# Seven projection units spread over the twelve steps of a chunk loop, and two conditioning quads moved with them

### What is the reference?

```python
mods = einsum('bd,lde->lbe', silu(c), ada_w) + ada_b      # shift, scale, gate of every sub-layer
h = rms_norm(x, norm_w[i, 0]) * (1 + sc_m) + sh_m
z, xbc, dt_raw, q, k, v = split(h @ w_in)                 # z: 1536 columns
...
lmat = where(tri, exp(where(tri, diff, 0.0)), 0.0)        # diff = acs[l] - acs[s]
cb = einsum('bclgn,bcsgn->bclsg', cc, bc)
y_diag = einsum('bclsg,bclsgr,bcsgrp->bclgrp', cb, lmat, xdt)
...
y_off = einsum('bclgn,bcgrpn,bclgr->bclgrp', cc, h_in, exp(acs))
...
y = y.reshape(bsz, s, SSD_INNER) * silu(z)
```

### Which lines change?

The z units 5 to 11 move from steps 0 to 6 of the loop to steps 0, 1, 2, 4, 6, 8 and 10, on TensorE, ScalarE and VectorE alike. The quads 9 and 10 move from steps 1 and 3 to steps 3 and 5, and their turns from steps 2 and 4 to steps 4 and 6. The instructions themselves and the order of the load queue stay as they were.

```diff
--- before.py
+++ after.py
@@ -437,6 +437,7 @@
         block_dst = lambda t, u: t.rearrange("p n (q c) -> p c q n", c=BASE)[:, 4 * (u % 4):4 * (u % 4) + 4]
         block_src = lambda bank: bank[:, :].rearrange("p (c q n) -> p c q n", c=4, q=4)[:, :, :, 0:NS]
         Z_WITH = {(0, 0): 7, (0, 1): 8, (0, 2): 9, (1, 0): 10}
+        Z_STEPS = (0, 1, 2, 4, 6, 8, 10)
         row_half = lambda c: slice(c % 2 * GC, c % 2 * GC + GC)
         DIFF_ON_DVE = (2, 5, 8, 11)
         SCAN = [(c, g) for c in range(SEQ // GC) for g in range(GH // 4)]
@@ -934,12 +935,12 @@
                 for n in range(12):
                     if n < 11:
                         decay_rows(n + 1)
-                    if n < 7:
-                        project("z0", some=(5 + n,))
-                    if n in (1, 3):
-                        ada_quad(9 + n // 2)
-                    elif n in (2, 4):
-                        ada_turn(8 + n // 2)
+                    if n in Z_STEPS:
+                        project("z0", some=(5 + Z_STEPS.index(n),))
+                    if n in (3, 5):
+                        ada_quad(8 + n // 2)
+                    elif n in (4, 6):
+                        ada_turn(7 + n // 2)
                     if n:
                         ssd_outputs(n - 1)
                 ssd_outputs(11)
@@ -1548,10 +1549,10 @@
                     act.wait_ge(d_shifted, shifted)
                     act.activation(flat(lmat[:, n % 2]), flat(lmat[:, n % 2]), ACT.Exp,
                                    scale=1.0 if n in DIFF_ON_DVE else -1.0).then_inc(d_decay, 1)
-                    if n < 7:
-                        stream("z0", copy_z, some=(5 + n,))
-                    if n in (1, 3):
-                        ada_copy(9 + n // 2)
+                    if n in Z_STEPS:
+                        stream("z0", copy_z, some=(5 + Z_STEPS.index(n),))
+                    if n in (3, 5):
+                        ada_copy(8 + n // 2)
                 silu_z()
                 for g in range(SSD_G):
                     act.wait_ge(d_gated, g + 1)
@@ -2123,8 +2124,8 @@
                 for b in range(NB):
                     link(dve.tensor_tensor(cb[:, b], cb[:, b], bc(one(C("triu")), P, SSD_G, P), ALU.mult))
                 for n in range(12):
-                    if n < 7:
-                        stream("z0", some=(5 + n,))
+                    if n in Z_STEPS:
+                        stream("z0", some=(5 + Z_STEPS.index(n),))
                     if n + 1 in DIFF_ON_DVE:
                         diff(n + 1)
                     weights(n)
```

### What does the profiler show before the change?

One profiled execution on the slowest core, in us unless ns is written; L12 is line 12 of the kernel. 1 busy time (PEld: TensorE's weight loads), 2 busy tenths in 40 slices (PEclk: granted clock), 3 DMA queues, 4 the chain that ended last, 5 costly groups with the idle time before them and its releaser, 6 DMA issues.

```text
span 1022.2 us, 24671 instructions
## 1 busy us (share of the span) xinstructions
PE 972.6 (95%) x8661; PEld 898.4 (88%) x8661; DVE 779.0 (76%) x1648; ACT 615.5 (60%) x1394; POOL 16.8 (2%) x18
## 2 busy tenths in 40 slices
PE   4999989899999999999999999999989999999997
PEld 4999978777899999888999989889877889999786
DVE  1688556677788888888888888877769988888855
ACT  2666666674776666447666685663454476666444
POOL 0000000000000000000000000112000000000000
PEclk8999999989999999999999999899999999999999
DMA  9867683537656666884576654133126756656562
GB/s 350 300 180 241 237 329 127 208 139 251 242 193 185 185 183 181 295 303 119 175 243 219 202 187 120 61 104 105 44 78 215 278 172 184 182 178 180 180 191 98
DMA packets 55829, 195.29 MB, mean 191 GB/s; under 512 B 6179, under 2 KB 8355, under 8 KB 55628
## 3 DMA queue, kind: packets, MB, share of 16 engines
q1 hardware_dynamic: 55756, 194.30, 57.9%
HBM read 193.20 MB, written 1.07 MB: 190 GB/s over the span
## 4 chain that ended last, share of the span: by engine, by line
PE 84%; DVE 10%; ACT 3%; issue 2%; DMA 1%; SPq 1%; DVEq 0%; ACTq 0%
PE proj L575 57%; PE acc L575 25%; DVE w_lo L1744 2%; DMA ada_long<-in_ada_stream 1%; DVE ada_sum L1759 1%; ACT w_hi L1287 1%; PE acc L842 1%; DVE yn L1915 0%; DVE y_mix L2145 0%; DVE x L1922 0%; DVE conv L1820 0%; DVE state L2304 0%; DVE ada_pairs L1759 0%; SPq L465 0%; DVE a_lo L2154 0%
## 5 line engine op out<-in xcount | busy, mean ns | idle before, releaser
L1744 DVE TENSOR_TENSOR w_lo<-raw,w_hi 128x512 fp32r<-128x512 f32 x522 | 355.9, 688 | 74.1 <-ACT w_hi L1287 71.9
L1287 ACT ACTIVATE w_hi<-raw 128x512 fp32r<-128x512 f32 x522 | 323.3, 624 | 130.2 <-PE acc L575 104.4
L575 PE MATMUL proj<-h_hi,w_hi 128*128 128x256 f32 x1384 | 396.1, 286 | 3.9 <-DVE conv L1820 1.4
L575 PE MATMUL proj<-h_lo,w_hi 128*128 128x256 f32 x1384 | 393.0, 284 | 0.0
L575 PE MATMUL proj<-h_hi,w_lo 128*128 128x256 f32 x1384 | 393.0, 284 | 0.0
L575 PEld LDWEIGHTS proj<-h_hi,w_hi 128*128 128x128 f32 x1384 | 266.9, 193 | 7.6 <-issue 2.2
L575 PEld LDWEIGHTS proj<-h_lo,w_hi 128*128 128x128 f32 x1384 | 267.1, 193 | 0.0
L575 PEld LDWEIGHTS proj<-h_hi,w_lo 128*128 128x128 f32 x1384 | 267.0, 193 | 0.0
L575 PE MATMUL acc<-w_hi,a_hi 128*128 128x512 f32 x304 | 121.8, 401 | 5.0 <-DVE w_lo L1744 1.9
L575 PE MATMUL acc<-w_lo,a_hi 128*128 128x512 f32 x304 | 118.7, 390 | 0.0
L575 PE MATMUL acc<-w_hi,a_lo 128*128 128x512 f32 x304 | 118.5, 390 | 0.0
(11 more groups left out here) (335 smaller groups left out, 1207.1 us busy)
## 6 DMA issues: line engine op xcount, KB each, us to landing
raw<-in_w_stream SPq DMA_DIRECT2D x264, 512.0 KB, 3.6
ada_long<-in_ada_stream SPq DMA_DIRECT2D x40, 512.0 KB, 7.3
ada_first<-in_ada_stream SPq DMA_DIRECT2D x24, 512.0 KB, 5.0
ada_out<-in_ada_stream SPq DMA_DIRECT2D x12, 512.0 KB, 4.6
ada_mid<-in_ada_stream SPq DMA_DIRECT2D x8, 512.0 KB, 6.9
ada_ssd<-in_ada_stream SPq DMA_DIRECT2D x8, 512.0 KB, 5.0
ada_ssd<-in_ada_stream SPq DMA_DIRECT2D x8, 256.0 KB, 12.4
bias<-bias_scratch SPq DMA_DIRECT2D x2, 1024.0 KB, 6.2
```

Of the source, the lines that this page charges most:

```text
L575: return pe.matmul(out, a, b, start=start, stop=stop, skip_group_check=True)
L1287: act.activation(hi, src, ACT.Copy).then_inc(w_rounded, 1)
L1744: dve.tensor_tensor(lo, src, hi.bitcast(F32), ALU.subtract).then_inc(w_split, 1)
```

### What were the times without the change?

| | |
|---|---|
| median of three runs | 1025.42 us (1023.19 to 1026.86) |
| the profiled execution's own time | 1024.0 us |
| its span in the profile | 1022.2 us |
| mean granted TensorE clock | 0.985 of full speed |
| TensorE matmul, busy | 972.6 us, 95% of the span |
| VectorE, busy | 779.0 us, 76% |
| ScalarE, busy | 615.5 us, 60% |
| DMA | 195.29 MB, mean 191 GB/s |

### What happened to the run time?

Run time went up by 1.2%.

| | kernel before | changed kernel |
|---|---|---|
| median | 1025.42 us (1023.19 to 1026.86) | 1038.35 us (1037.34 to 1039.59) |
| ratio, 95% interval | | 1.0123 [1.0097, 1.0149] |
| span in the profile | 1022.2 us | 1036.6 us |
| mean granted clock | 0.985 | 0.981 |
| TensorE matmul, busy | 972.6 us | 976.0 us |

What follows compares the result with a forecast made beforehand. TensorE bounds steps carrying z units; in steps 7 to 11 it waits for ScalarE and VectorE. Some 7 us idle less 1 gained is plus 6; with 1 to 3 for the clock, plus 8: 1033.0 us, range 1028.0 to 1038.0.

Steps and rivals of the forecast that it cites:

- The load: Quad 10's tiles wait for quad 9, ending 5.1 us later; unit 10 lands near 190.2, step 4's weights near 194.
- The idle time of TensorE in step 5: TensorE, with nothing but quad 10 in step 5, wants step 4's weights at 187: some 7 us idle.
- the late load: Loads behind the moved quad 9: some 7 us of TensorE idle in step 5, plus 1 to 3 us for the clock.
- The spacing: Z units spread over the loop: a z step and a light one take 7.6 us already, so about 1 us gained.
- The clock's term: Behind the long idle stretch the clock falls, and z unit 9 (3.1 us at full clock) pays 1 to 3 us.
- second term: The spread of the z units in the loop, by itself worth a gain of only about 1 us.
- The strongest way to the other side: Loads hide, clock holds in the broken-up light steps, loop saves 2 us: 1023.5 us; faster given 0.05.

### Why the prediction named the right cause and came out too low

The forecast was 1033.0 us, 8 us more than before; measured were 1038.35 us, 12.9 more. The main cause is the place of quad 9. Its slots are those that quad 10's tiles are loaded into, and the load queue issues in program order, so when the quad moved from step 1 to step 3 the four tiles and z unit 10 behind them were issued 5.1 us later. With the whole change the kernel was 1.23% slower; with quad 9 alone put back into step 1, 0.31%.

The smaller sums below are of one stage: from the issue of quad 9's tiles to the issue of the next conditioning tiles behind the gating. It took 70.90 us before and 82.63 in the changed kernel, so 11.7 us of the loss lie in it. With quad 9 alone put back it took 75.43 us: its place costs 7.2 us, and the rest, mainly the spacing of the z units, 4.5.

**The load.** The forecast had unit 10 land near 190.2 us, 5.1 us later than before, and step 4's weights ready near 194. The trace has 190.6 and 194.4, with 1.1 us of later start in both, so unit 10 came 4.4 us later and not 5.1. This part held.

**The idle time of TensorE in step 5.** It was put at some 7 us. It came as 3.47 us of waiting for quad 10's own tiles, a quad slowed to 3.33 from 1.95 us by the lower clock, and 1.60 us of waiting for the weights: 6.45 us together. That quad 10 would wait for its tiles as well was not seen; it changed little, since both waits run side by side. It did mean that reordering the queue so that unit 10 came early gave back only 3.0 us in the stage. With the 1 to 3 us for the clock behind the wait, the forecast had some 9 us for the late load; the 7.2 us above stand in their place.

**The spacing: the step that failed.** The forecast said that a z step and a light one take 7.6 us together already, so the spread alone would save about 1 us. With quad 9 back in its place the spread kernel was 0.31% slower [0.11%, 0.51%], and the stage 4.5 us longer, where the forecast had 1 us less. The pair itself was right: in that kernel two pairs took 7.62 and 7.61 us, at full clock. Wrong was that this price would hold to the end. TensorE waited 1.85 and 1.49 us in the light steps, the clock fell to 1.2 GHz, and what ran in it was z unit 11, now in step 10: 4.51 us in place of 3.07. It waited 3.08 us more, the clock fell again, and the first accumulation took 4.76 us in place of 3.03. With matmuls of no use in the gaps of that kernel the granted clock stayed at full and the stage took 71.45 us, 4.0 less.

That does not make the spacing neutral at equal clock. The kernel before has its own low stretch, 202.3 to 212.5 us, and it isn't free: three blocks of matmuls in it (2.75, 1.96 and 2.69 us) are in its chain of waits. In the spread kernel with quad 9 back the clock was low for as long, some 10 us, and TensorE was busy for 64.18 us in place of 63.88; it was idle for 11.25 in place of 7.02. What the kernel before would take with its own gaps filled wasn't tried.

**The clock's term.** It was put at 1 to 3 us, for z unit 9 behind the long wait. In the changed kernel four stretches of the loop and what follows it ran low, and z unit 9 (4.57 us), z unit 10 (4.71 us) and the first accumulation (4.52 us in place of 3.03) all lay in them. With its gaps filled by matmuls of no use, as long as the gaps, the changed kernel's stage took 76.49 us, 6.1 less, at unchanged waits for loads. 4.0 of these 6.1 us came back with quad 9 in its place as well and so go with the spacing; the 2.1 left for the late load are what the forecast allowed. The Trainium skill, "TensorE: Matmul & The Clock Gate", section "HAM oscillation — how this bites in real kernels", tells of a kernel whose bursts of matmuls each start slow behind a wait for a DMA; the trace agrees for quad 10 (3.33 us, its window from 190 to 192 us at 0.50), and shows the same behind waits for VectorE.

**The sum.** Of the stage's 11.7 us, quad 9's place costs 76.49 - 71.45 = 5.0 us with the clock held at full, the spacing 71.45 - 70.90 = 0.6 us against a kernel before that has its own low stretch, and the clock in the gaps 82.63 - 76.49 = 6.1 us. Told by what was moved, it is 7.2 us for the late load, forecast 9, and 4.5 for the spacing, forecast a gain of 1: two errors of opposite sign, so by luck the total came out nearer than its second term. The strongest way to the other side, loads early enough to hide and a clock that holds in the broken-up steps, met neither condition: the changed kernel shows the wait of 7.66 us on ScalarE, and the clock fell even where the loads were early.

What stays open: behind the stage, in code that no kernel here changed, the profiled executions took 801.9 us before, 803.5 to 804.0 with the loop changed and 806.7 to 807.1 with the filling. So of the clock's 6.1 us in the stage the whole kernel showed about 3. The low clock lasted longer there in the filled kernels, 20.4 to 20.6 us in place of 6.8 in the changed kernel; why it did, and whether that is all of the 3 us, is not known. The medians separate the small terms less well than the stage does, and the stage is one execution of each kernel: how it varies from one to the next wasn't measured.

The Trainium skill, "Perfetto Trace Analysis", section "Optimization Strategy", says that interleaving regimes with different busy engines may improve performance. Here TensorE's z units were interleaved with steps bound by the other engines, and no gain was measured: 1.0031 [1.0011, 1.0051] with the loads early, 1.0016 [0.9999, 1.0033] with the clock held up as well.

### What carries over to other kernels?

Before an instruction is moved, look for what it frees: here a block of 1.95 us held the slots that the next loads of an in-order queue stood waiting for, and when it ended 5.1 us later, all loads behind it were issued 5.1 us later. And when a long matmul block is broken up by waits, price it at the clock that the waits leave, not at the one of the unbroken block: here idle times of 1.85 and 1.49 us cost another 1.4 us in the z unit behind them.

### What did the runs show of the hardware?

- During or soon after idle times of 1.5 to 3.5 us between bursts of matmuls the granted clock fell to 0.50 and stayed there while TensorE was busy again: in the changed kernel 206 to 208 us is fully busy at 0.50, and in the kernel before the clock stayed low from 202.3 to 212.5 us. A z unit of 24 matmuls took 3.08 us at full clock and 4.5 to 4.7 us when the clock was low for most of it.
- A matmul of the identity with 256 columns of plain float32 is two instructions and takes 0.45 us (26 instructions, 13 matmuls, in 5.88 us), against 0.13 us for one of the rounded operands of a z unit (24 in 3.08 us).
- Matmuls whose results nobody reads kept the clock at 1.00 through the whole loop of the changed kernel and made its stage 6.1 us shorter, though TensorE's busy time in it rose from 68.33 to 73.92 us.
